# One transformer layer with two gated feed-forward branches and a mixer: another order of work at the branch borders, turned pieces in six PSUM banks, FoX queries and keys projected already turned, and five tiles of the first sums on TensorE

## The edit

Borders: the columns of the next shift and scale are made before the end of the branch; three of the four parts of the first token tile are normalised before the first piece is scaled; one ScalarE rounding and one VectorE remainder of the next weights move from the end of the branch into the modulation. The eight turned pieces lie in six banks (two of tps, two of mps, two of the pair that is not in use) and TensorE turns five of them before the first unit. Eight A tiles move from the last block of the first down projection to the gate and up blocks before it. Blocks 2 to 5 of the input projection are multiplied with the weights as the stationary operand, so that their product comes out turned, and the turning by TensorE and the copies by VectorE go. In the opening, tiles 1, 3, 7, 10 and 13 of the first sixteen are summed by TensorE straight from the landed tile, and later A tiles alternate with W tiles instead of coming two to one at first.

```diff
+BY_PE = (1, 3, 7, 10, 13)
+
+WIDE = NB // (2 * DB)
...
-WOVEN = "WW" + 6 * "AAW" + 4 * "AW" + 16 * "AW" + 16 * "AW" + 4 * "W"
+WOVEN = "WW" + 44 * "AW" + 2 * "AAW"
...
-    pl["gu1"] += [Block(at, gu_ada, 2) for b in range(OPEN_FF, FB - 2)]
+    pl["gu1"] += [Block(at, gu_ada, 2) for b in range(OPEN_FF, FB - 4)]
     more_q = at["a"] // 8 - 1
-    gu_more = [1, 3, 4, 5, 7, 8, 9, 11, 12, 13, 14, 15]
-    pl["gu1"] += [Block(at, pattern(16, gu_more), 2, more_q) for b in range(2)]
-
-    pl["down1"] = [Block(at, pattern(22, list(range(4, 20))), 1) for n in range(DB)]
+    gu_more = [4, 5, 6, 7, 8, 9, 10, 11, 12, 13, 14, 15]
+    pl["gu1"] += [Block(at, pattern(16, gu_more), 2, more_q) for b in range(4)]
+
+    pl["down1"] = [Block(at, pattern(22, list(range(4, 20 if n < DB - 1 else 12))), 1) for n in range(DB)]
...
-        fills("mod" + f, 8, "a" if f == "1" else "va")
+        fills("mod" + f, 8 if f == "1" else 4, "a" if f == "1" else "va")
...
+        def piece_bank(name, cp):
+
+            if cp in (2, 3):
+                return mps[:, cp - 2, :]
+            if cp in (4, 5):
+                return pair[(FIRST[name].g + 1) % 2][:, cp - 4, :]
+            return tps[:, fill_of(name, cp) % 2, :]
+
+        def fill_of(name, cp):
+
+            return tp[name] + (cp if cp < 2 or name == "mod1" else cp - 4)
...
-                    sp.wait_ge(start_used, n - START_RING + 1)
+                    before = n - START_RING
+                    if before in BY_PE:
+                        sp.wait_ge(start_turned, BY_PE.index(before) + 1)
+                    else:
+                        sp.wait_ge(start_used, by_dve(before + 1))
...
                 for cp in range(8):
-                    if cp >= 4:
-                        hi_unit(b, cp)
-                    modulate_piece(cp, name, h0, v)
-
-            def modulate_piece(cp, name, h0, v):
-
-                t0 = tp[name]
-                if taken[t0 + cp][0] == "a":
+                    act_piece(cp, name, h0, v)
+                    if cp in (2, 3, 5, 7):
+                        hi_unit(b, {2: 3, 3: 4, 5: 5, 7: 6}[cp])
+                hi_unit(b, 7)
...
-                    ins.then_inc(t_taken["a"], 1)
-                    act.wait_ge(t_taken["a"], taken[t0 + cp][1])
-                else:
-                    act.wait_ge(t_taken["v"], taken[t0 + cp][1])
+                    ins.then_inc(piece_scaled(name, cp)[0], 1)
+                act.wait_ge(*piece_scaled(name, cp))
+                hi_piece(cp, h_hi)
...
                     hi_unit(following, 2)
-                    hi_unit(following, 3)
                     square_x(k_x, 2)
                     square_x(k_x, 3)
                     root(k_x)
...
-                if turn < 3 and at == OPEN - 3:
-                    for cp in (2 * turn + 2, 2 * turn + 3):
-                        modulate_piece(cp, "mod1", HR["ffn1"], 0)
...
+                if turn < 3 and at == OPEN - 2:
+                    for cp in (2 * turn + 2, 2 * turn + 3):
+                        modulate_piece(cp, HR["ffn1"], 0)
...
-                                act.drain()
-                                if n > 3:
-                                    act.wait_ge(t_full, tp["fqk"] + 2 * (n - 3))
-                                stage(win[n - 1], lambda t: s[:, t, :], -FOX_SCALE if n <= 4 else 1.0)
+                                stage(win[n - 1], heads_of(fqk, n - 3), -FOX_SCALE if n <= 4 else 1.0)
...
+            def normalise_tile0(h):
+                c = slice(h * NB, (h + 1) * NB)
+                nc.vector.tensor_scalar(y[:, 0, c], x[:, 0, c], rstd[:, 0:1], None, ALU.mult).then_inc(xn_ready, 1)
 
             def lo_piece(th, cp, dst_hi, dst_lo):
                 dve.wait_ge(t_hi, TH[th] + cp + 1)
...
 
-
                 def scale(cp):
-                    scale_piece(tp[name], cp, a_col, shift)
+                    dve.drain()
+                    dve.wait_ge(*piece_full(name, cp))
+                    for c in range(2):
+                        k, half = 2 * cp + c, slice(c * SEQ, (c + 1) * SEQ)
+                        ins = nc.vector.tensor_scalar(tmp[:, cp % 2, half], piece_bank(name, cp)[:, half],
+                                                      a_col[:, k:k + 1], shift[:, k:k + 1], ALU.mult, ALU.add)
+                    ins.then_inc(piece_scaled(name, cp)[0], 1)
 
                 def lo(cp):
                     lo_piece(name, cp, h_hi, h_lo)
 
                 def weights(u):
                     run(b, start=u, stop=u + 1)
+                for h in range(DB - 1):
+                    normalise_tile0(h)
                 scale(0)
+                normalise_tile0(DB - 1)
                 lo(0)
                 scale(2)
                 lo(1)
+                weights(1)
+                lo(2)
                 weights(2)
-                lo(2)
+                lo(3)
+                scale(4)
                 weights(3)
-                scale(4)
-                lo(3)
                 lo(4)
                 weights(4)
                 scale(6)
                 lo(5)
+                weights(5)
                 lo(6)
-                weights(5)
+                weights(6)
                 lo(7)
-                run(b, start=6)
+                run(b, start=7)
 
             def gain_columns(v, pre):
...
 
-
+                dve.wait_ge(t_taken["a"], taken[gate_fill][1])
+                last = slice((DB - 1) * NB, DB * NB)
                 for t in range(TT):
                     of_t = slice(t, t + 1)
                     power(k + t, D, DB, of_t)
-                    evac_y(b, k, DB - 1, gate, gate_fill, [t])
+                    ins = nc.vector.tensor_tensor(y[:, t, last], pair[b.g % 2][:, t, :], gate[:, last], ALU.mult)
+                    if t == TT - 1:
+                        ins.then_inc(evac[b.g % 2], 1)
                     refine(k + t, of_t)
                     for h in range(2):
                         c = slice(h * XB, (h + 1) * XB)
                         nc.vector.scalar_tensor_tensor(x[:, t, c], y[:, t, c], rstd[:, of_t], x[:, t, c],
                                                        ALU.mult, ALU.add).then_inc(x_ready, 1)
-                    if following is not None:
-                        lo_unit(following, t)
+                if following is not None:
+                    lo_unit(following, 0)
 
 
             pre = pl["pre"][0]
...
+                if n in BY_PE:
+                    continue
                 if n == 5:
                     small_tiles()
...
-                if place == 0 and turn:
+                if place == 1 and turn:
+                    quarter_columns(turn)
+                lo_unit(pre, n)
+                if place == 1 and turn:
                     lo_piece("mod1", 2 * turn, h_hi, h_lo)
                     lo_piece("mod1", 2 * turn + 1, h_hi, h_lo)
-                if place == 2 * OPEN - 2:
-                    quarter_columns(turn + 1)
-                lo_unit(pre, n)
                 if turn == 0 and place < 2:
                     lo_piece("mod1", place, h_hi, h_lo)
+            quarter_columns(3)
+            run(pl["gu1"][0], stop=1)
             lo_piece("mod1", 6, h_hi, h_lo)
             lo_piece("mod1", 7, h_hi, h_lo)
             for n, b in enumerate(pl["gu1"][:OPEN_FF]):
-                run(b, {3: lambda: hidden(pl["gu1"][n - 1])} if n else None)
+                run(b, {3: lambda: hidden(pl["gu1"][n - 1])} if n else None, start=0 if n else 1)
                 if n:
                     lo_hid(tp["hid1"] + 2 * (n - 1), TH["hid1"] + 2 * (n - 1), 4 * (n - 1))
...
                     power(N_XM, D, 2)
-                    normalise_tile0(N_XM)
-                    dve.drain()
-                    shift = gain_columns(6, G_PRE["ffn2"])
+                    refine(N_XM)
                     modulate("mod2", shift, first)
 
                 for start, count in RUNS[gu]:
...
                     break
+                mod_columns(pl[down][-1])
+                dve.drain()
+                shift = gain_columns(3, G_PRE["mix"])
                 branch_end(pl[down][-1], k_y, gate_ffn, fills[-1], pl["win"][0])
 
 
                 win = pl["win"]
-                mod_columns(pl["down1"][-1])
                 power(N_X1, D, 2)
-                normalise_tile0(N_X1)
-                shift = gain_columns(3, G_PRE["mix"])
+                refine(N_X1)
                 modulate("modmix", shift, win[0])
 
                 def take_qa():
...
-                    if u == 2 and n >= 4:
-                        if n == 4:
-                            dve.wait_ge(t_full, tp["kpe"] + 1)
-                            for k, rows in enumerate((slice(0, ROPE), slice(ROPE, P))):
-                                ins = nc.vector.tensor_copy(krT[rows, k, :], tps[rows, tp["kpe"] % 2, 0:SEQ])
-                            ins.then_inc(t_taken["v"], 1)
-                        for k in range(2):
-                            h = 4 * (n - 4) + 2 * k
```

(145 more changed lines are left out.)

10 lines of the change are left out of this document (5 added, 5 removed).

## What the kernel has to compute

```python
mod = silu(c) @ w_ada + b_ada                        # 2048 x 18432
sh1, sc1, gt1, sh2, sc2, gt2, sh3, sc3, gt3 = split(mod, 9)
h = rmsnorm(x, g_ffn1_pre) * (1 + sc1) + sh1
x = x + 0.5 * gt1 * rmsnorm((silu(h @ w1_gate) * (h @ w1_up)) @ w1_down, g_ffn1_post)   # width 5632
h = rmsnorm(x, g_mix_pre) * (1 + sc2) + sh2
x = x + gt2 * rmsnorm(mixer(h), g_mix_post)
h = rmsnorm(x, g_ffn2_pre) * (1 + sc3) + sh3
x = x + 0.5 * gt3 * rmsnorm((silu(h @ w2_gate) * (h @ w2_up)) @ w2_down, g_ffn2_post)

def mixer(h):
    q_a, kv_a, k_pe, fq, fk, fv, f_logit = split(h @ w_in)      # 512, 256, 64, 3 x 1024, 8
    # 8 latent-attention heads from q_a, kv_a, k_pe (w_uq, w_ukv, rotary part of 64)
    # 8 forgetting-attention (FoX) heads of 128 from fq, fk, fv, with a bias from cumulated log_sigmoid(f_logit)
    return concat(o_mla, o_fox) @ w_o
```

## Where the time went without the edit

| what | before |
|---|---|
| time, median of three runs (us) | 1930.14 (1929.25 to 1932.81) |
| profiled execution, own time (us) | 1928.47 |
| its span in the trace (us) | 1926.7 |
| PE busy (us, share of the span) | 1848.1 (96%) |
| DVE busy | 1350.2 (70%) |
| ACT busy | 894.4 (46%) |
| DMA, mean over the span | 253 GB/s |
| DVE adding one tile to the first sums (L899) | 60 times, mean 1284 ns |

### Its profile

How to read it: one execution, slowest core, us unless ns; L and a number is a source line. 1 busy time by engine, 2 the same in 40 slices (tenths; PEclk the granted TensorE clock), 3 DMA queues, 4 the chain that set the end, 5 groups by cost and what they waited for, 6 DMA issues and landing times.

```text
span 1926.7 us, 23962 instructions
## 1 busy us (share of the span) xinstructions
PE 1848.1 (96%) x8562; PEld 1531.0 (79%) x8562; DVE 1350.2 (70%) x1606; ACT 894.4 (46%) x1135; POOL 0.2 (0%) x4
## 2 busy tenths in 40 slices
PE   3999999999999999789999997999999999999998
PEld 3788888888888788577889786888888888888886
DVE  6987877778878888879886686877544554444444
ACT  4577644444444334544446546444444444434443
POOL 0000000000000000000000000000000000000000
PEclk9999999999999999899999998999999999999999
DMA  9996888888989988678893494888766666566663
GB/s 372 395 383 219 268 274 272 273 284 309 323 291 329 347 311 310 243 227 289 293 298 119 151 319 120 294 275 290 234 193 187 189 192 186 175 196 195 191 193 131
DMA packets 264867, 488.34 MB, mean 253 GB/s; under 512 B 21718, under 2 KB 32332, under 8 KB 264524
## 3 DMA queue, kind: packets, MB, share of 16 engines
q1 hardware_dynamic: 263904, 486.67, 75.8%
q10 hardware_dynamic: 876, 0.53, 0.1%
HBM read 485.04 MB, written 2.10 MB: 253 GB/s over the span
## 4 chain that ended last, share of the span: by engine, by line
PE 86%; DVE 6%; DMA 2%; DVEq 2%; ACT 2%; issue 1%; SPq 0%; ACTq 0%
PE pair L1368 27%; PE pair L1370 27%; PE pair L1369 27%; PE tps L1426 2%; DVE acc L886 2%; DVE start_acc L899 1%; DVE w_lo L867 1%; DVEq L875 1%; DMA raw<-in_w_down 1%; DMA start_raw<-in_w_ada 1%; DMA raw<-in_w_in 1%; ACT w_hi L527 1%; PE mps L1470 1%; PE mps L1453 0%; DVEq L898 0%
## 5 line engine op out<-in xcount | busy, mean ns | idle before, releaser
L527 ACT ACTIVATE w_hi<-raw 128x1024 fp32r<-128x1024 f32 x634 | 668.1, 1056 | 908.0 <-PE pair L1370 479.5
L867 DVE TENSOR_TENSOR w_lo<-raw,w_hi 128x1024 fp32r<-128x1024 f32 x634 | 769.6, 1218 | 420.0 <-ACT w_hi L527 415.8
L1368 PE MATMUL pair<-w_hi,h_hi 128*128 128x512 f32 (+1 forms) x1792 | 704.2, 393 | 12.5 <-DVE w_lo L867 11.2
L1370 PE MATMUL pair<-w_hi,h_lo 128*128 128x512 f32 (+1 forms) x1792 | 697.3, 389 | 0.0
L1369 PE MATMUL pair<-w_lo,h_hi 128*128 128x512 f32 (+1 forms) x1792 | 696.7, 389 | 0.0
L1368 PEld LDWEIGHTS pair<-w_hi,h_hi 128*128 128x128 f32 x1792 | 337.7, 188 | 84.8 <-issue 11.4
L1370 PEld LDWEIGHTS pair<-w_hi,h_lo 128*128 128x128 f32 x1792 | 337.4, 188 | 70.2
L1369 PEld LDWEIGHTS pair<-w_lo,h_hi 128*128 128x128 f32 x1792 | 338.0, 189 | 67.0
L886 DVE SCALAR_TENSOR_TENSOR acc<-raw,c_col,acc 128x512 f32<-128x512 f32 x420 | 315.7, 752 | 45.9 <-DMA raw<-in_w_ada 10.7
L1368 PE MATMUL pair<-w_hi,hid_hi 128*128 128x512 f32 x704 | 276.6, 393 | 3.2 <-DVE w_lo L867 3.2
L1370 PE MATMUL pair<-w_hi,hid_lo 128*128 128x512 f32 x704 | 274.3, 390 | 0.0
(11 more groups left out here) (174 smaller groups left out, 674.5 us busy)
## 6 DMA issues: line engine op xcount, KB each, us to landing
raw<-in_w_ada SPq DMA_DIRECT2D x224, 512.0 KB, 4.6
raw<-in_w_gate SPq DMA_DIRECT2D x176, 512.0 KB, 4.0
raw<-in_w_up SPq DMA_DIRECT2D x176, 512.0 KB, 3.9
raw<-in_w_down SPq DMA_DIRECT2D x176, 512.0 KB, 4.1
start_raw<-in_w_ada SPq DMA_DIRECT2D x64, 512.0 KB, 8.1
raw<-in_w_in SPq DMA_DIRECT2D x56, 512.0 KB, 4.6
raw<-in_w_o SPq DMA_DIRECT2D x32, 512.0 KB, 5.1
raw<-in_w_uq SPq DMA_DIRECT2D x12, 256.0 KB, 4.6
```

The source lines that it names most:

```text
L527: nc.scalar.activation(w_hi[:, w % HI_RING, :, 0:n], raw[:, r % RING, :, 0:n], ACT.Copy).then_inc(hi_ready, 1)
L867: nc.vector.tensor_tensor(w_lo[:, r % RING, :, 0:n], raw[:, r % RING, :, 0:n], w_hi[:, w % HI_RING, :, 0:n], ALU.subtract).then_inc(raw_us ...
L1368: nc.tensor.matmul(o, hi, wh, start=first and kk == 0, stop=False, skip_group_check=added)
L1370: ins = nc.tensor.matmul(o, lo, wh, start=False, stop=last and kk == 1, skip_group_check=added)
```

## Expected

TensorE, busy for 96% of the span, was taken as the bound, so only its waits could shrink: opening 5 us, two borders 5 us, first down projection about 2 us, FoX's costs and savings; sum 13 us, to 1917 us, range 1909 to 1926.

## Timing with the edit

Change in run time: -0.83%.

| what | before | after |
|---|---|---|
| time, median of six runs each (us) | 1930.45 (1929.25 to 1932.81) | 1913.74 (1910.04 to 1920.23) |
| profiled execution, own time (us) | 1928.47 | 1911.35 |
| its span in the trace (us) | 1926.7 | 1909.5 |
| PE busy (us, share of the span) | 1848.1 (96%) | 1856.0 (97%) |
| DVE busy | 1350.2 (70%) | 1339.0 (70%) |

The ratio of after to before is 0.9917, with a 95% interval of 0.9901 to 0.9933: 16.7 us faster by the medians. TensorE is busy for 7.8 us more and the span is 17.2 us shorter, so most of the gain is waiting time that went and none of it is work that was dropped. A stretch run at the lower clock counts as busy, so part of the gain does not show as waiting.

The account below looks back on a forecast made before the run.

Parts of the forecast that it names:

- Where the time could come from: Whole kernel: gains only where TensorE, busy 96% of the span, waits: opening, two borders, few places where it outruns VectorE.
- Borders, the step that failed: Two borders, with 19.0 us of waits for the normalised y: about 5 us less for both together.
- one rounding of weights less between the squares of x: Borders: of two roundings of 1.99 us between the squares of x one leaves, about 1 us.
- columns and the first scaling made earlier: Borders: columns made earlier and the first piece scaled sooner give about 1.5 us more.
- Turning five pieces first: Borders: turning five pieces first at a low clock takes part of the gain back; no size given.
- The earlier squares of x: Borders: one of two 1.99 us roundings between the squares of x leaves, about 1 us.
- Opening: Opening: five tiles on TensorE and less idle time from 50 to 75 us, together 5 us less.
- five tiles taken from VectorE: Opening: takes 6.4 us off VectorE's 20.5 us; transfers run nearly at its pace, so about half counts, 3 us.
- TensorE's later waits: Opening, 50 to 75 us: TensorE's idle 2.6 us should mostly go, as A tiles no longer come two to one.
- First feed-forward branch: Last block of the first down projection: eight A tiles fewer, so about 2 us of 14.4 us w_lo waits go.
- FoX: FoX: 32 turned units cost 4 us more; transposes that go, some 3.5 us, cancel that; short copy waits go, 1 us.
- The way to slower: Spread A tiles delay quarter sums, about 4 us at three turns; turned units cost 4 us, borders give nothing: 1936 us.

## Review

### Why the prediction was right on the whole, and where it was wrong

The kernel took 1913.74 us instead of 1930.45, against a forecast of 1917 us (1909 to 1926). No single cause carries the 16.7 us. The largest one is at the two borders: TensorE turns five of the eight pieces of the new activation ahead of the first unit, partly in time in which it had waited (0.5 and 0.8 us). With that order alone put back, the kernel took 1919.33 us, about 5.8 us more by the ratios, and at the second border all of the 3.1 us behind the first turned piece came back (53.1 against 50.0 us; 53.1 before the change). That the total fell into the range owes something to luck: opening and borders gave 4.4 us more than forecast, the borders by another mechanism, and the last block of the first down projection, with the blocks before it, gave 1.5 us less.

- **Where the time could come from.** The forecast looked for the gain only where TensorE waits: the opening, the borders and places where it outruns VectorE. The traces agree for the larger part: TensorE's busy time rose by 7.8 us while the span fell by 17.2 us. But some of the gain is in time in which TensorE was busy and slow: about 1.7 us of the opening, and about half of the 3.1 us at the second border, where the waits that went are only 1.6 us.
- **Borders, the step that failed.** The forecast gave 5 us for both and drew them from the chain up to the first unit: one rounding of weights less between the squares of x, about 1 us, and columns and the first scaling made earlier, about 1.5 us, at each border. Turning five pieces first was booked as a loss. Measured were 7.9 us. The rounding was sized well: with the old order of the weights put back, the first turned piece came 0.84 us later at each border. The 1.5 us mostly did not come: from the last square of y to the first unit the borders shortened by only 0.6 us (13.70 to 13.08) and 0.5 us (13.40 to 12.92). With only three pieces turned ahead of that unit it was 12.48 and 12.37 us. So the columns and the earlier scaling brought some 0.4 and 0.2 us, and the two extra pieces took 0.6 us back at each border. What was booked as a loss was the gain. The turns themselves did get dearer, as forecast, by 0.7 us at the second border against the run with the old order of turning. But 2.2 us of waits went, 1.4 of them a wait for w_lo that ScalarE brought about by standing idle for a piece not yet turned, and the units took 1.7 us less, because the clock was back at its upper level after 5.8 instead of 7.5 us. The link from the gaps to the later clock is argued from fourteen borders in seven traces, ten of them with five pieces first (2.7 to 6.0 us) and four with three (5.8 to 8.3 us).
- **The earlier squares of x did not show in the time.** With the old order of the weights the kernel took 1912.97 us, no measurable difference, although 0.84 us are seen on the chain at each border. At the second border that execution got the upper clock after about 2.7 us and won 1.4 us back.
- **Opening: right in total for a different split.** The forecast gave 5 us: 3 us for five tiles taken from VectorE, and 2 us for TensorE's later waits. Measured were 6.5 us, 5.25 up to the first unit. Of these, 1.9 us are VectorE's relief (the columns start at 33.31 instead of 35.22 us), about 1.7 us are TensorE's pace, and about 1.6 us are warming turns that no longer delay the first unit (with all sixteen tiles on VectorE and the new order of the turns it started at 41.94 us, before the change at 43.56 us). The pace shows in the run with all sixteen tiles on VectorE: the sixteen column matmuls took 3.68 instead of 2.00 us. With idle turns in place of the tiles they took 1.90 us. TensorE summing tiles is thus also what brings it up to pace, which the forecast had not priced. The later part gave 1.3 instead of 2 us. Three waits for w_lo from 59 to 67 us, 2.6 us together, are gone, but two new waits of 1.57 us for the quarter sums took that back. What is left is that the same 648 matmuls of the units took 148.1 instead of 149.3 us, and the cause of this is open.
- **First feed-forward branch: the waits as forecast, the time not.** Eight tiles fewer in the last down block were to take about 2 us of waits for w_lo away. The two waits of 1.15 us there are gone, but up to the last square of y the time fell by 1.15 us only. Part of the rest is a sum of columns that now stands ahead of the last units (783.62 us) and stood behind them (802.07 us). One more sum of columns (four turns) in the gate and up blocks, which the forecast left out, goes with 0.6 us more there. No run separates these.
- **FoX: about right in total, with other terms.** The forecast was a cost of 4 us for turned units against 3.5 us of transposes and 1 us of short waits, a gain of 0.5 us. Measured was a gain of 2.0 us. The turned units cost more than thought: a block takes 23.1 us (876.27 to 899.38 in the changed kernel) instead of 21.9 (887.12 to 908.98 before), about 5 us for four. The four groups of turns that go, 0.79 us each, give back 3.2 us, and the wait of 2.0 us behind the copy of the rotary key goes. The rest is the clock: in the kernel before, it stood at 0.83 from 860 to 870 us, some 1.7 us of lost work, and in the changed kernel the same loss lies ahead of block 2 and so counts in the border. Without it the change to FoX is worth about 0.3 us in these two traces. With the FoX part alone put back the kernel took 1917.14 us, 2.5 us more than the changed kernel with intervals that overlap; in that trace the clock fell behind the rotary wait as well, which cost a further 1.7 us.
- **The way to slower.** The forecast was that spread A tiles reach the quarter sums late and TensorE stands about 4 us at each of three turns. It happens, but at two turns and for 1.57 us each in the changed kernel.

### What to carry to other kernels

Where TensorE must wait for a chain of other engines, give it the work that is already possible in that time, and keep it without gaps from its first useful instruction on: here it is worth more that no engine waits for a turn between the units, and that the clock is back early, than that the first unit starts as early as it can. Count a move of work onto an idle TensorE twice, once for the engine it relieves and once for the pace at which TensorE does what follows. A wait of 2 us may cost more than 2 us, so short waits in the middle of dense work deserve their own term.

### What the runs showed of the hardware that was not expected

- **A short wait can be followed by the lower clock, and need not be.** With the same wait of 1.57 us at about 127 us, the changed kernel has a clock of 1.00 in the window from 120 to 140 us:

```profile
120.00:140.00 20.00, 18.43 (x90) 15.24 (x89) 15.55 (x17) 15.58 (x24) 0.00 (x0) 1.00 0.87 316
```

and the run with FoX as rows, whose program is the same up to there, has 0.91 (20 us at 0.91: 1.8 us of work lost):

```profile
120.00:140.00 20.00, 18.43 (x83) 15.05 (x82) 15.03 (x16) 15.09 (x24) 0.00 (x0) 0.91 0.81 292
```

The traces of all six kernels with the new order of the later tiles have two such waits, of 1.6 to 2.1 us; the clock fell right behind one of them in three traces and behind none in the other three. Losses of this kind explain little of why executions of one kernel lie so far apart (six of the changed kernel 10 us): its fastest and its slowest, 1910.04 and 1920.23 us, have the same mean clock of 0.992 over the span, where a difference of 0.001 is 1.9 us of work. Where the 10 us come from stays open.

- **In the opening the recorded clock does not tell the pace.** Sixteen turns of the identity took 3.65 us in the kernel before and 1.92 us in the changed one, and the granted clock reads 1.00 in both windows. In the run with idle turns it reads 0.50 from 31.40 to 34.40 us, where turns go at the slow pace. Before the first change on record, the duration of a known instruction is the better measure.
- **Turns alone brought TensorE up to pace.** Forty turns of the identity with no product among them took 6.24 us in the run with idle turns; at the pace of 3.65 us for sixteen they would have taken 9.1 us. In the kernel before, sixteen and twenty turns with the column matmuls between them stayed slow (3.65, 4.26 and 3.58 us); no run here shows what makes the difference.
